# The mixer and the gate/MLP stage of a hybrid decoder layer in one block, with the last sample rows turned later and the set-up fill cut in pieces

## The diff under test

- The five engine programs of phase B become functions (`mixer_sync` and so on) that phase CDE calls first in its own block, so no barrier stands between the two stages. The end-of-block waits for the state's store (`nsp_out`) move to the very end of the kernel.
- The gate stage's bank ring starts with bank 7 and then takes banks 0 to 6 in the order in which the mixer leaves them; its first groups wait for the mixer's last readers of them (`free_bank`).
- The sample rows are turned (`mt(16)`) and copied (`keep_m(16)`) behind item 10, and each `pB` item waits for that copy.
- The load of `w_o` is issued behind the first item of the gate stage, once the state has been stored. The buffer `hout` of that state moves to the memory of `acs2[0]`. The x loads wait for item 22 too.
- GpSimd's fill of `acs2` and `md`, all in step n == 7 before, is spread over the steps 1, 2, 3 and 6; the zeroing of `hst_bf` goes to step 8.

```diff
@@ chunks(): TensorE's order at the end of the mixer
                 gB(9)
                 pB(9)
-                mt(16)
                 gA(10)
                 pA(10)
                 gB(10)
                 pB(10)
+                mt(16)
...
+            def free_bank(pe, k):
+                wait_release(pe, by_unit[max(n for n in by_unit if n % 7 == k)])
...
-            with nc.Block() as block:
-                @block.sync
-                def _(e):
+            def mixer_sync(e):
...
                 e.dma_start(out=nsp.rearrange("(blk q) n -> q blk n", q=128), in_=hout).then_inc(*nsp_out.up("nsp"))
-                    sp.wait_ge(raw_out, "p")
-                    sp.wait_ge(nsp_out, "nsp")
...
@@ ScalarE
-                    keep_m(16)
                     gate_tanh("A", 10)
                     gate_tanh("B", 10)
+                    keep_m(16)
...
@@ GpSimd, in the loop over the 12 tiles ahead
-                        if n == 7:
-                            pool.wait_ge(zeroed, "md")
-                            e.tensor_copy(out=heads(md[0:64], 16), in_=NEG[0:64]...)
-                            for half in range(2):
-                                cols = acs2[half][0:64, 0:2048].rearrange("p (c l) -> p c l", l=128)
-                                e.memset(acs2[half][0:64, :], 0.0)
-                                e.tensor_copy(out=cols[:, :, 64 * half:64 * half + 64], in_=idb[0:64, 0:64]...)
-                                i = e.memset(cols[0:1, :, 64 * half:64 * half + 1], 0.0)
-                            e.memset(acs2[0][0:64, 0:2048]...[0:1, :, 64:128], 1.0)
-                            e.tensor_copy(out=acs2[0][0:64, 2048:2112], in_=idb[0:64, 0:64]).then_inc(*mask_set.up("prompt"))
-                            pool.wait_ge(ac_lo, 4)
-                            e.memset(hst_bf, 0.0).then_inc(*zeroed.up("hst_bf"))
+                        if n in (1, 2):
+                            half = n - 1
+                            cols = acs2[half][0:64, 0:2048].rearrange("p (c l) -> p c l", l=128)
+                            e.memset(acs2[half][0:64, :], 0.0)
+                            e.tensor_copy(out=cols[:, :, 64 * half:64 * half + 64], in_=idb[0:64, 0:64]...)
+                        if n == 3:
+                            for half in range(2):
+                                e.memset(cols[0:1, :, 64 * half:64 * half + 1], 0.0)
+                            e.memset(acs2[0][0:64, 0:2048]...[0:1, :, 64:128], 1.0)
+                            e.tensor_copy(out=acs2[0][0:64, 2048:2112], in_=idb[0:64, 0:64])
+                        if n == 6:
+                            pool.wait_ge(zeroed, "md")
+                            e.tensor_copy(out=heads(md[0:64], 16), in_=NEG[0:64]...).then_inc(*mask_set.up("prompt"))
+                        if n == 8:
+                            pool.wait_ge(ac_lo, 4)
+                            e.memset(hst_bf, 0.0).then_inc(*zeroed.up("hst_bf"))
...
-        def phase_CDE():
+        def phase_CDE(mixer_sync, mixer_tensor, mixer_scalar, mixer_vector, mixer_gpsimd, free_bank, used):
...
+            ORDER = [7] + [(used + i) % 7 for i in range(7)]
+
             def bank(*x):
-                return banks[ring[x] % 8]
+                return banks[ORDER[ring[x] % 8]]
...
                 n = ring[x] - 8
                 if n < 0:
+                    if ring[x]:
+                        free_bank(pe, ORDER[ring[x]])
                     return
...
                 @block.sync
                 def _(e):
+                    mixer_sync(e)
...
+                    sp.wait_ge(uv, "B", 22)
                     sp.wait_ge(gA_mm, 24)
...
                 @block.tensor
                 def _(e):
+                    mixer_tensor(e)
...
                         wait_bank(pe, "pB", it)
+                        pe.wait_ge(m_kept, 16)
...
                 @block.gpsimd
                 def _(e):
+                    mixer_gpsimd(e)
...
-                    e.dma_start(out=wo, in_=w_o.rearrange("(kc p) n -> p kc n", p=128)).then_inc(*wo_in.up("wo"))
                     for it in range(EARLY, 40):
...
                         pool.wait_ge(uv, "B", it)
                         e.tensor_tensor(out=mgT[:, dm, c0:c0 + n], ...)
+                        if it == EARLY:
+                            pool.wait_ge(nsp_out, "nsp")
+                            e.dma_start(out=wo, in_=w_o.rearrange("(kc p) n -> p kc n", p=128)).then_inc(*wo_in.up("wo"))
...
-        phase_B()
-        phase_CDE()
+        phase_CDE(*phase_B())
```

More of the change, by code:

```diff
@@ L870, in build_program @@
         woa_src = w_oa.rearrange("(kv g d) n -> kv d g n", kv=2, g=4)
+        nsp_out = landed("nsp_out", ["nsp"])
+        m_kept = signal("m_kept", range(17))
         raw_out = landed("raw_out", [("s", l) for l in range(1, 4)] + ["p"])
@@ L926, in phase_B @@
             yfm = S3.fview(o_xb[1], 512)
-            hout = S3.fview(o_xb[1] + 512, 1024).rearrange("p (a c) -> p a c", a=8)
             rawtm = arena[:, O_G + 2112:O_G + 3648]
@@ L935, in phase_B @@
             acs2 = [S3.bf(NT) for _ in range(2)]
+            hout = acs2[0][:, 0:2048].bitcast(F32).rearrange("p (a c) -> p a c", a=8)
             Eall = S3.f32(3 * 272).rearrange("p (j c) -> p j c", j=3)
@@ L1081, in phase_B @@
             h0b_in = [landed("h0b_%d_in" % j, [s for s in PC if s % 2 == j]) for j in range(2)]
-            nsp_out = landed("nsp_out", ["nsp"])
             zeroed = signal("b_zeroed", ["carry", "hst", "md", "hst_bf"])
@@ L1134, in phase_B @@
             m_tr = signal("m_turned", CH)
-            m_kept = signal("m_kept", CH)
             st_mm = signal("st_mm", [(ci, g) for ci in PC for g in range(2)])
@@ L1155, in wait_bank, with wait_release @@
                 n = unit[x] - 7
-                if n < 0:
-                    return
-                b = by_unit[n]
+                if n >= 0:
+                    wait_release(pe, by_unit[n])
+            def wait_release(pe, b):
                 if b[0] == "P":
@@ L2035, in phase_CDE, with load_md, load_gz @@
-        def phase_CDE():
+            def mixer_sync(e):
+                sp = Eng(seen["sp"], e)
+                for i in range(3):
+                    e.dma_start(out=scv[i * 16:(i + 1) * 16, :], in_=sconv[:, i, :]).then_inc(*scv_in.up(i))
+                e.dma_start(out=snw, in_=vecs[:, 3, :]).then_inc(*snw_in.up("snw"))
+                def load_md(ci):
+                    c = Chunk(ci)
+                    sp.wait_ge(acd_out, 2)
+                    for p in range(2):
+                        if ci:
+                            sp.wait_ge(seg_mm, ci - 1, 2 * p + 1)
+                        e.dma_start(out=c.md[112:115, 2 * p:2 * p + 2].rearrange("j q h l -> j (q h) l"),
+                                    in_=acsd[:, 8 * p:8 * p + 8, c.c0:c.c0 + c.R]).then_inc(*md_in[p].up(ci))
+                def load_gz(ci):
+                    rows = rows_of(ci)
+                    if ci >= 2:
+                        sp.wait_ge(y_gz, ci - 2, 1)
+                    e.dma_start(out=gz[ci % 2][0:rows], in_=gzd[ci * 128:ci * 128 + rows, :]).then_inc(*gz_in[ci % 2].up(ci))
+                sp.wait_ge(zeroed, "md")
+                sp.wait_ge(ac_lo, 4)
+                for j in range(3):
+                    e.dma_start(out=acsd[j], in_=acs[32 * j:32 * j + 16, :]).then_inc(*acd_out.up(j))
+                for d in range(2):
+                    sp.wait_ge(ones_set, d)
+                    for j in range(3):
+                        r0 = 64 + 16 * j
+                        e.dma_start(out=acs2[d][r0:r0 + 16, :], in_=acs[32 * j + 16:32 * j + 32, :]).then_inc(*ac2_in.up(d, j))
+                load_md(0)
+                load_gz(0)
+                load_gz(1)
+                for ci in PC:
+                    load_md(ci + 1)
+                    if ci + 2 < 17:
+                        load_gz(ci + 2)
+                    if ci == 11:
+                        sp.wait_ge(raw_kept, 2)
+                        for l in range(1, 4):
+                            e.dma_start(out=ncs[:, l - 1, :], in_=rawtm[3 + l * 16:3 + (l + 1) * 16, :]).then_inc(*raw_out.up("s", l))
+                        e.dma_start(out=ncp, in_=rawtm[0:3, :]).then_inc(*raw_out.up("p"))
+                sp.wait_ge(hout_set, 1)
+                e.dma_start(out=nsp.rearrange("(blk q) n -> q blk n", q=128), in_=hout).then_inc(*nsp_out.up("nsp"))
@@ new lines, in mixer_scalar, with raw, tanh, exp @@
+            def mixer_scalar(e):
+                act = Eng(seen["act"], e)
+                def raw(S, j):
+                    n = pn[S, j]
+                    act.wait_ge(cproj, S, j)
+                    if n >= 2:
+                        act.wait_ge(cmm, *PR[n - 2])
+                        act.wait_ge(carried, *PR[n - 2])
+                    e.copy(out=rawb[n % 2][:, 3:515], in_=bank("P", S, j)[:, :]).then_inc(*raw_set.up(S, j))
+                def tanh(S, j):
+                    n = pn[S, j]
+                    act.wait_ge(cmm, S, j)
```

(170 more changed lines are left out.)

1245 lines of the change are left out of this document (516 added, 729 removed).

## The program it belongs to

```python
h = _rmsnorm(x, norm1)
q, k, v, z, xbc, dt_raw, g_a, g_b = _split(h @ w_in)
a_out, k_new, v_new = _swa_prompt(q, k, v, sinks)      # sample group: _swa_sample
m_out, conv_new, ssm_new = _mamba_branch(z, xbc, dt_raw, conv_prev, ssm_prev, conv_w, conv_b,
                                         dt_bias, a_log, d_skip, ssm_norm)
merged = jax.nn.sigmoid(g_a) * (a_out @ w_oa) + jax.nn.sigmoid(g_b) * (m_out @ w_ob)
x = x + merged @ w_o
hm = _rmsnorm(x, norm2)
x = x + jnp.square(jax.nn.relu(hm @ w_up)) @ w_down

# inside _mamba_branch: a convolution of width 4, then per chunk of 128 rows and per head
wmat = cb[:, :, :, None] * _segsum_exp(a_cs)           # a causal mask of exp(a_cs[l] - a_cs[s])
y_diag = jnp.einsum("bcghls,bcsghp->bclghp", wmat, x)
h = h * d_c[..., None, None] + s_c                     # the state, from chunk to chunk
yg = yg * lax.rsqrt(jnp.mean(yg * yg, axis=-1, keepdims=True) + EPS)
```

## Where the time went without the edit

| what | value |
|---|---|
| median of 3 executions | 1213.55 us (1212.98 to 1396.54) |
| the profiled execution | 1212.42 us, span 1210.9 us on its slowest core |
| spans of the 8 cores | 1203.9 to 1210.9 us |
| TensorE matmuls busy | 1112.3 us, 92% of the span |
| VectorE busy | 651.6 us, 54% |
| ScalarE busy | 472.6 us, 39% |
| GpSimd busy | 449.1 us, 37% |
| mean DMA rate | 81 GB/s |
| mean granted clock of TensorE, slowest core | 0.983 |

### Its profile

One profiled execution on the slowest core, in us unless ns is written; L12 is line 12 of the kernel. 1 busy time (PEld: TensorE's weight loads), 2 busy tenths in 40 slices (PEclk: granted clock), 3 DMA queues, 4 the chain that ended last, 5 costly groups with the idle time before them and its releaser, 6 DMA issues.

```text
span 1210.9 us, 22925 instructions; the slowest of 8 cores (1203.9 to 1210.9 us)
## 1 busy us (share of the span) xinstructions
PE 1112.3 (92%) x7263; PEld 567.0 (47%) x7394; DVE 651.6 (54%) x1115; ACT 472.6 (39%) x850; POOL 449.1 (37%) x599
## 2 busy tenths in 40 slices
PE   1799998899999799799999999999999999999994
PEld 0445556355555455344444454444444444444441
DVE  1467666579999675222223555345454545363557
ACT  3476564578888554122222434111111111112143
POOL 2402901445655464133222222333333333333253
PEclk9999999999999899889999999999999999999998
DMA  8992011202123560095503604342516161625034
GB/s 202 200 197 60 36 43 33 47 20 46 38 46 64 90 94 10 17 131 62 152 31 105 156 1 77 81 70 54 104 38 137 40 135 41 134 45 96 19 123 165
DMA packets 89520, 98.12 MB, mean 81 GB/s; under 512 B 10601, under 2 KB 69481, under 8 KB 89372
## 3 DMA queue, kind: packets, MB, share of 16 engines
q0 software_dynamic: 40144, 38.31, 22.8%
q1 hardware_dynamic: 49260, 58.33, 15.7%
HBM read 111.93 MB, written 24.63 MB: 113 GB/s over the span
## 4 chain that ended last, share of the span: by engine, by line
PE 54%; issue 1%; DVE 1%; ACT 1%; POOL 0%; POOLq 0%; DVEq 0%; ACTq 0%
PE bank L2307 19%; PE bank L2343 18%; PE bank L2286 4%; PE bank L2249 3%; PE bank L2257 3%; PE bank L2261 3%; PE bank L2253 2%; PE bank L2365 1%; DVE arena L2514 1%; PE bank L2332 1%; PE bank L2273 1%; ACT arena L2399 0%; DVE arena L2531 0%; ACT arena L2431 0%; DVE arena L2476 0%
## 5 line engine op out<-in xcount | busy, mean ns | idle before, releaser
L2307 PE MATMUL bank<-arena 128*128 128x512 bf16 (+1 forms) x1256 | 233.0, 342 | 2.9 <-ACT arena L2399 1.6
L2343 PE MATMUL bank<-arena 128*128 128x512 bf16 x998 | 223.9, 380 | 6.5 <-DVE arena L2514 4.1
L2574 POOL TENSOR_TENSOR arena<-arena 128x512 bf16<-128x512 bf16 x128 | 134.5, 1053 | 220.4 <-ACT arena L2411 220.4
L2411 ACT ACTIVATE arena<-bank 128x512 bf16<-128x512 f32 (+1 forms) x136 | 79.5, 584 | 349.7 <-PE bank L2307 346.7
L2514 DVE TENSOR_TENSOR arena<-arena,bank 128x512 f32<-128x512 f32 x256 | 174.4, 687 | 66.4 <-PE bank L2343 64.1
L2307 PEld LDWEIGHTS bank<-arena 128*128 128x128 bf16 x1280 | 107.7, 98 | 121.2 <-issue 2.0
L2343 PEld LDWEIGHTS bank<-arena 128*128 128x128 bf16 x1024 | 97.6, 98 | 122.7 <-issue 6.9
L2531 DVE SCALAR_TENSOR_TENSOR arena<-arena,bank 128x128 f32<-128x128 f32 x128 | 35.9, 343 | 150.1 <-PE bank L2365 150.1
L1289 PE MATMUL bank<-arena 128*128 128x512 bf16 x369 | 90.8, 385 | 2.3 <-PEq L411 1.5
L2588 POOL TENSOR_TENSOR arena<-arena 128x512 bf16<-128x512 f32 (+1 forms) x29 | 28.9, 1003 | 100.0 <-DVE arena L2453 75.5
L535 PE MATMUL bank<-arena 128*128 128x512 bf16 (+1 forms) x264 | 62.6, 387 | 3.2 <-DMA arena<-w_in 2.2
(11 more groups left out here) (255 smaller groups left out, 1764.9 us busy)
## 6 DMA issues: line engine op xcount, KB each, us to landing
arena<-xin SPq DMA_DIRECT2D x32, 512.0 KB, 9.4
arena<-w_up POOLq DMA_DIRECT2D x8, 1024.0 KB, 13.1
arena<-w_down POOLq DMA_DIRECT2D x8, 1024.0 KB, 18.5
arena<-sssm SPq DMA_DIRECT2D x16, 512.0 KB, 5.7
nss<-arena SPq DMA_DIRECT2D x16, 512.0 KB, 3.6
yout<-arena SPq DMA_DIRECT2D x16, 512.0 KB, 2.6
gzd<-arena SPq DMA_DIRECT2D x16, 256.0 KB, 2.2
arena<-ssmt POOLq DMA_DIRECT2D x16, 256.0 KB, 3.7
```

The costliest lines, as they stand in the source:

```text
L2307: i = e.matmul(banks[6 + m % 2][:, o:o + n], lhsT=wup[p % 2][:, kc, f * 128:(f + 1) * 128], rhs=hT[:, kc, c0:c0 + n], start=(kc == 0), sto ...
L2343: i = e.matmul(banks[down_bank[m]][:, :], lhsT=upT[k % 2][:, f, j0:j0 + 128], rhs=wdn[p % 2][:, f, half * 512:(half + 1) * 512], start=(f ...
L2411: e.activation(out=rl[m % 2][:, 0:c], in_=banks[6 + m % 2][:, 0:c], func=AF.Relu).then_inc(*rl_set.up(k, w))
L2574: i = e.tensor_tensor(out=upT[k % 2][:, w, 0:n], in0=r[:, 0:n], in1=r[:, 0:n], op=ALU.mult)
```

## Measured

New time over old: 0.9852, so faster.

The changed kernel takes 1195.91 us in the median of six executions (1192.57 to 1343.71), the kernel before 1213.26 us beside it (six executions, 1211.29 to 1396.54). The ratio is 0.9852, with a 95% interval from 0.9831 to 0.9872: 17.4 us less by the medians. The highest value of each kernel comes from an execution in which the cores of a die had a lower clock; the ratio leaves these out, and without them the medians are 1212.98 and 1194.59 us, 18.4 us apart.

A forecast was written before the change was run, and what follows sets the result against it. TensorE, busy for 92% of the span, was taken to set the pace. Idles of 4.5 + 4.3 + 4.8 us and 8.3 us of slow clock made 21.9 us, less 1.5 us: 1193 us, range 1188 to 1200.

The forecast's parts named there:

- The main cause: TensorE, busy for 92% of the span, sets the pace; its idles at set-up and seam go, with the slow clock behind them.
- The idles: TensorE's waits: 4.5 us at the set-up, 4.3 us before the turn, 4.8 us at the block boundary, all expected to go.
- The slow clock: Behind each idle TensorE's clock is at about half for 5.0, 6.5 and 5.5 us; upper bound of the loss 8.3 us.
- The small matmuls behind the barrier: Matmuls of 64 columns in the last slow stretch, which may not halve, making 8.3 us an upper bound.
- The allowance of 1.5 us: Taken off the 21.9 us sum for small matmuls and a short wait of the next stage on the copied sample rows.
- time given back there should reach the end almost whole: Behind the three changed places TensorE works without gaps, so time won there should shorten the whole kernel almost fully.
- the strongest rival: From the follow-ups: the chip grants less clock elsewhere, as near 730 us, when a slow stretch goes; no chance given.
- The way to the other side: Fill pieces slow the convolution, the turn stalls TensorE on shared banks, later weights come late: about 1216 us.

## Review

### Why the prediction was right, and where it was off

The forecast was 1193 us with a range from 1188 to 1200; measured were 1195.91 us. The direction and the main cause were right. The terms added up to a gain of 20.4 us; measured were 17.4 us, and 18.4 us between the medians of the executions that the ratio compares.

**The main cause.** TensorE, busy for 92% of the span before, sets the end, and the change takes away three idles of it, at the set-up (4.5 us), ahead of the turn of the last sample rows (4.3 us) and at the barrier (4.8 us), with the stretches at about half clock behind each. With the fill alone put back in one piece the kernel took 1205.5 us, with the turn alone put back ahead of gate item 10 1204.86 us, and with the barrier alone put back 1204.71 us, against 1195.91 us with the change. The kernel before took 1216.0 us beside these runs and 1213.26 us beside the changed kernel, so the ratios compare better: 0.991 each instead of 0.985, about 7 us. In TensorE's own stages these parts are worth 6.7, 6.55 and 5.95 us. Three more parts of the change were not tested alone: the later load of `w_o`, the later x loads and the moved buffer `hout`. On the slowest core of the changed kernel none of TensorE's longer waits behind the seam ends on a load.

**The idles.** They were said to be 4.5 + 4.3 + 4.8 = 13.6 us. All three are gone in the changed kernel. Put back one by one they measured 4.53, 4.33 and 4.43 us; the barrier's is shorter because the turn now fills 0.4 us of it while GpSimd finishes its last merge at the same time as before.

**The slow clock.** The granted clock behind the three idles had been read as 0.50 over 5.0 us, 0.52 over 6.5 us and 0.51 over 5.5 us, and these lengths times the missing share gave a bound of 8.3 us. The stages up to the last gate item shrank by 6.7 + 12.25 + 1.85 = 20.8 us, which leaves 20.8 - 13.6 = 7.2 us for the clock. The mechanism holds; the term was 1.1 us too large for the median core. Its rows came from core 6, the slowest, and the slow stretch behind one and the same idle is not equally long on all cores. Behind the turn of the sample rows, after an idle of 4.3 us on every core, cores 2, 4 and 6 of the kernel before had 0.52 to 0.55 over 6.5 us, and the other five 0.74, as core 1:

```profile
500.31:506.81 6.50, 6.11 (x27) 2.59 (x28) 1.20 (x2) 1.18 (x2) 0.00 (x0) 0.74 0.00 0
```

Behind the barrier three cores had 0.69 over 5.5 us where core 6 had 0.51. On core 6 alone the three stages shrank by 22.4 us (58.0, 268.3 and 131.5 us became 51.3, 254.9 and 129.2 us), which leaves 8.8 us for the clock: there the bound was not too large. The small matmuls behind the barrier had been suspected of not halving; on core 6 the gate stage gained 2.3 us where the bound had 2.7 us, so they explain 0.4 us at most. The Trainium skill (TensorE: Matmul & The Clock Gate, section "What's actually happening") says that TensorE's clock is gated to one of two levels by how busy the engine has been of late. The trace agrees: 0.54 behind an idle of 4.53 us, 1.00 in the same stretch when the idle is gone.

**The allowance of 1.5 us.** It was taken off for those small matmuls and for a short wait of the next stage for the copied sample rows. The wait is there, but it is 0.13 us: the copy ended at 495.85 us, TensorE's matmul ahead at 495.86 us, and the group that needs the copy started at 495.99 us. With the allowance the sum was 20.4 us, near the 20.8 us that the stages shrank by. That is partly luck: what it mainly made up for was the shorter slow stretch of the other cores, which it was not meant for.

**The step that failed: "time given back there should reach the end almost whole".** Of 20.8 us won by the last gate item, 19.05 us are left at the last down matmul. Two losses were not in the sum, though the cause of one, the renumbered ring, stands in the diff. First, the gate stage's bank ring now starts with bank 7, so that the two banks of the first output projection belong to other groups than before, and the code waits there for the last `pB` of all instead of the last `pA`: an idle of 1.12 us, 1.3 us in the stage. With that wait made exact, for the two banks alone, the stage fell from 5.8 to 4.5 us, its length in the kernel before; the kernel then took 1196.71 us, a ratio of 0.9846 against 0.9852, too near for the times to tell. Second, an `up` group of the MLP ran in part at the low clock level on four of eight cores, at 0.72 to 0.78 instead of 1.00 over 6 us, about 1.5 us each. The rest of the difference to the timed 17.4 us (or 18.4 us) is not assigned: the metric takes the slowest of eight cores, whose first convolution matmul starts anywhere between 183 and 191 us, in a part of the program that the change leaves alone.

**Was the clock given back elsewhere?** That was the strongest rival once the slow `up` group had been seen. The counts speak against it: with the fill, the turn or the barrier put back alone, and so one of the slow stretches, the group was slow on five, five and eight of eight cores; with none put back it was slow on four, and on five with the exact wait. A second place varies in the same way, near 200 us in the set-up, where a slow stretch lengthens the stage by about 1 to 1.6 us. It was there on one core with the change, and on four with the turn put back, five with the barrier put back and three with the exact wait, though these four kernels are alike up to that place. So whether a core has such a stretch differs between cores and executions without any edit. Why all eight cores of the one profiled execution of the kernel before escape it at the `up` group, with the same idles of 1.25 and of 1.35 or 1.57 us ahead of it, stays open; taken alone it would fit the rival.

**The way to the other side** was that the fill's pieces slow the convolution and that the turn stalls TensorE on the shared banks. It did not come about. The pieces do hold up VectorE, whose operation beside the last piece took 1.75 us instead of 0.29 us, but TensorE was busy for 6.00 of 6.00 us from 231 to 237 us. The Trainium skill (SBUF — State Buffer, section "Who interferes with whom") says that a VectorE operation in a two-port mode and one of GpSimd exclude each other for a whole instruction; the 1.75 us beside GpSimd's copy of 1.88 us agree with it.

**What stays open.** The turn and the barrier put back alone are worth 6.55 + 5.95 = 12.5 us, and the change won 12.25 + 1.85 = 14.1 us with both. Of these 1.6 us, 0.4 us are the barrier's shorter idle; the slow stretches were also shorter in the two runs (0.61 over 5.5 us behind the barrier on the slowest core, against 0.51 on the slowest core before), but what sets their length was not tested.

### What to carry to other kernels

An idle of the engine that sets the end is worth more than its length: here 13.6 us of idle brought 20.8 us back, and the granted clock in the stretch behind each idle says beforehand how much more, if it is read on several cores and not on the slowest alone. When a buffer ring is renumbered, look for the waits of the next user that named the old owners; a wait on "the last reader of all" in their place is safe and costs an idle. Moving a dependent step behind one more independent group is enough when the group (about 6 us here) is longer than the chain it waits for.

### What the runs showed of the hardware

- The same idle has slow stretches of different lengths behind it. In one execution of the kernel before, the 6.5 us behind an idle of 4.32 or 4.33 us had a granted clock of 0.52 to 0.55 on three cores and of 0.74 on five. With the turn put back (idle 4.33 us) the time from the turn to the gate stage was 7.4 us on one core and 8.9 us on another. The Trainium skill (TensorE: Matmul & The Clock Gate, section "What's actually happening") notes that the number of slow matmuls varies from run to run; here it varies between the cores of one run.
- A slow stretch can stand behind short idles too: 1.25 us and 1.35 us, with 0.6 us of matmuls between them, had a granted clock of 0.72 over 6 us behind them on core 2 of the changed kernel, and the same two idles a clock of 1.00 on cores 1, 3 and 4. Over the five kernels with pieces of the change the `up` group there was slow on 27 of 40 cores. That the two idles cause it was not tested.
- It can also stand behind no idle at all: on core 2 of the changed kernel the clock was 0.66 from 200 to 205 us, and TensorE had been busy for 13.00 of the 13 us ahead, part of them with matmuls of only 16 and 64 columns.
- A barrier between two blocks costs more than the wait for the last engine: TensorE started 2.5 us after GpSimd's last instruction, and its idle was 4.43 us in all.
